# One transfer of x in whole 16 KB rows, behind the row with c, in place of four of 4 KB pieces

### Which function is being tuned?

```python
mod = jax.nn.silu(c) @ w_ada[l] + b_ada[l]
shift1, scale1, gate1, shift2, scale2, gate2 = jnp.split(mod[:, None, :], 6, axis=-1)
u = rms_norm(h, g_mix[l]) * (1.0 + scale1) + shift1
proj = u @ w_in[l]          # queries, keys, values, latents, branch gates
y_a = sliding_window_gqa(...) @ w_br_a[l]
y_b = latent_attention(...) @ w_br_b[l]
merged = jax.nn.sigmoid(gpre_a) * y_a + jax.nn.sigmoid(gpre_b) * y_b
h = h + gate1 * (merged @ w_out[l])
u = rms_norm(h, g_ffn[l]) * (1.0 + scale2) + shift2
f = (jax.nn.silu(u @ w_ffn_gate[l]) * (u @ w_ffn_up[l])) @ w_ffn_down[l]
h = h + gate2 * f
```

### What was edited?

x is loaded by one transfer instead of four, each partition's 16 KB in one piece. The row with c is now issued first, x second, `lane` third. The squares of the first two tiles of x, which ScalarE made ahead of the sigmoids of c, now come behind them, and all squares wait for the whole of x.

```diff
-        x_in = [sem(f"x_in{n}") for n in range(KT // 2)]
+        x_in = sem("x_in")
...
         def _(sp):
-            for k in range(0, KT, 2):
-                sp.dma_start(u[:, k:k + 2, :], x_t[:, k:k + 2, :]).then_inc(x_in[k // 2], 16)
-                if k == 0:
-                    sp.dma_start(first_rows, rows[:, 0:ROW_GATES]).then_inc(c_in, 16)
-                    sp.dma_start(lane[:], per_lane).then_inc(lane_in, 16)
+            sp.dma_start(first_rows, rows[:, 0:ROW_GATES]).then_inc(c_in, 16)
+            sp.dma_start(u[:], x_t).then_inc(x_in, 16)
+            sp.dma_start(lane[:], per_lane).then_inc(lane_in, 16)
             sp.dma_start(gate_rows, rows[:, ROW_GATES:]).then_inc(rows_in, 16)
...
             def square_x(k):
-                if k % 2 == 0:
-                    act.wait_ge(x_in[k // 2], 16)
                 if k >= 2:
                     act.wait_ge(xstat_full, k - 1)
                 nc.scalar.activation(sq[:, k % 2, :], u[:, k, :], ACT.Square).then_inc(xsq_done, 1)
 
             act.preload_act_table_set("sigmoid_and_others")
-            square_x(0)
-            square_x(1)
-
             act.wait_ge(c_full, 2)
             for half in range(2):
                 nc.scalar.activation(csilu[:, half * HALF:(half + 1) * HALF], bank[1 + half][:], ACT.Sigmoid).then_inc(c_sig, 1)
             act.wait_ge(lane_in, 16)
             nc.scalar.activation(ccol[:], lane[:, L_C:L_C + KT], ACT.Sigmoid).then_inc(c_sig, 1)
 
-            for k in range(2, KT):
+            act.wait_ge(x_in, 16)
+            for k in range(KT):
                 square_x(k)
```

### What did one profiled run look like?

One profiled execution on the slowest core, in us unless ns is written; L12 is line 12 of the kernel. 1 busy time (PEld: TensorE's weight loads), 2 busy tenths in 40 slices (PEclk: granted clock), 3 DMA queues, 4 the chain that ended last, 5 costly groups with the idle time before them and its releaser, 6 DMA issues.

```text
span 264.6 us, 2246 instructions; the slowest of 8 cores (261.3 to 264.6 us)
## 1 busy us (share of the span) xinstructions
PE 217.6 (82%) x867; PEld 80.5 (30%) x867; DVE 88.8 (34%) x176; ACT 50.9 (19%) x96; POOL 20.4 (8%) x21
## 2 busy tenths in 40 slices
PE   1998796999999899999647694898877988877785
PEld 0332232344244334566311221232111222211134
DVE  0247999532314848992341203110100020100004
ACT  2344312334543123230200004100000100100000
POOL 2002995000000000000000000000000000000000
PEclk9999599999999999998858887688888888888888
DMA  6999999999999999999999999999999999999991
GB/s 154 269 343 353 325 350 346 305 351 347 339 337 313 331 350 343 334 359 333 333 359 341 342 338 346 311 315 346 342 346 344 341 350 344 338 346 339 324 301 61
DMA packets 14013, 85.93 MB, mean 325 GB/s; under 512 B 1670, under 2 KB 2350, under 8 KB 5681
## 3 DMA queue, kind: packets, MB, share of 16 engines
q1 hardware_dynamic: 13540, 85.27, 95.9%
q0 software_dynamic: 112, 0.27, 0.5%
q10 hardware_dynamic: 350, 0.25, 0.3%
HBM read 85.50 MB, written 0.27 MB: 324 GB/s over the span
## 4 chain that ended last, share of the span: by engine, by line
DMA 52%; PE 29%; DVE 12%; ACT 3%; SPq 2%; issue 1%; DVEq 0%; ACTq 0%
DMA ring<-w_ffn_gate 24%; PE bank L722 15%; DMA ring<-w_down 12%; DMA ring<-w_br 9%; DVE junk L524 8%; DMA ring<-w_ada 7%; PE bank L802 2%; PE bank L803 2%; PE bank L857 1%; PE bank L913 1%; PE bank L914 1%; PE bank L949 1%; PE bank L779 1%; PE bank L938 1%; SPq L304 1%
## 5 line engine op out<-in xcount | busy, mean ns | idle before, releaser
L722 PE MATMUL bank<-ring,u 128*64 128x512 f32 (+2 forms) x288 | 73.9, 639 | 10.6 <-DMA ring<-w_ffn_up 5.1
L524 DVE CUSTOM_DVE_ANT_0 junk<-ring,csilu,lane 128x1024 f32<-128x1024 f32 x32 | 47.0, 1469 | 16.2 <-DMA ring<-w_ada 15.6
L722 PEld LDWEIGHTS bank<-ring,u 128*64 128x64 f32 x288 | 26.1, 152 | 54.8 <-issue 23.4
L722 PE MATMUL bank<-ring,fT 128*64 128x512 f32 (+1 forms) x136 | 25.5, 521 | 7.2 <-DMA ring<-w_down 5.9
L699 DVE TENSOR_TENSOR sg<-sg,bank 128x512 f32<-128x512 f32 (+1 forms) x3 | 1.9, 642 | 52.1 <-ACT sg L501 52.1
L327 POOL TENSOR_TENSOR u<-u,rs 128x512 f32<-128x512 f32 x8 | 17.1, 2172 | 0.1
L503 ACT ACTIVATE fT<-bank 128x512 f32<-128x512 f32 (+1 forms) x3 | 1.7, 563 | 75.3 <-PE bank L1007 75.3
L722 PEld LDWEIGHTS bank<-ring,fT 128*64 128x64 f32 x136 | 9.2, 154 | 22.8 <-DMA ring<-w_down 11.5
L722 PE MATMUL bank<-ring,csb 128*64 128x512 f32 x64 | 15.5, 605 | 0.0
L759 PE MATMUL bank<-ring,u 128*128 128x256 f32 x16 | 6.4, 483 | 5.2 <-issue 2.6
L722 PE MATMUL bank<-ring,oAT 128*64 128x512 f32 x16 | 5.6, 859 | 6.1 <-DMA ring<-w_br 6.1
(11 more groups left out here) (180 smaller groups left out, 185.9 us busy)
## 6 DMA issues: line engine op xcount, KB each, us to landing
ring<-w_ada SPq DMA_DIRECT2D x16, 1024.0 KB, 18.2
ring<-w_down SPq DMA_DIRECT2D x9, 1024.0 KB, 29.4
ring<-w_gate SPq DMA_DIRECT2D x8, 1024.0 KB, 20.7
ring<-w_ffn_gate SPq DMA_DIRECT2D x8, 1024.0 KB, 33.1
ring<-w_ffn_up SPq DMA_DIRECT2D x8, 1024.0 KB, 32.0
ring<-w_ga SPq DMA_DIRECT2D x4, 1024.0 KB, 12.1
ring<-w_gb SPq DMA_DIRECT2D x4, 1024.0 KB, 12.6
ring<-w_br SPq DMA_DIRECT2D x4, 1024.0 KB, 21.6
```

Source lines behind the costliest of these rows:

```text
L524: product = nc.vector.tensor_tensor_reduce(out=junk[:], in0=w[:, n * D:(n + 1) * D], in1=csilu[:], scale=1.0, scalar=bcol[:, b_at + at + k ...
L722: last = mm(dst[half * T:(half + 1) * T, 0:n], left, w[:, half * n:(half + 1) * n], start=start, stop=stop)
```

### How long did it take before?

| | |
|---|---|
| time, median of 3 runs | 265.73 us (265.0 to 268.68) |
| span of the profiled execution (slowest core) | 264.6 us |
| spans of the 8 cores in it | 261.3 to 264.6 us |
| TensorE busy | 217.6 us (82%) |
| VectorE busy | 88.8 us (34%) |
| ScalarE busy | 50.9 us (19%) |
| GpSimd busy | 20.4 us (8%) |
| moved by DMA | 85.93 MB, mean 325 GB/s |
| chain that ended last | DMA 52%, TensorE 29%, VectorE 12% |

### What was predicted before the run?

The weight stream was taken to bound the kernel. About 1 us gained from larger rows, less 0.4 us for x starting later, gave about -0.7 us net, with compute delays absorbed or hidden: 265.0 us, range 263.3 to 267.0 us.

### What happened to the run time?

The edit cost 0.94% of the run time.

Over 20 runs each, the kernel after took 269.32 us in the median against 265.93 us for the kernel before. The ratio of their times is 1.0094, with a 95% interval of 1.0070 to 1.0119: slower, by about 2.5 us (0.0094 x 265.93). The range of the prediction ended at 267.0 us. The medians stand further apart than the ratio says, because the ratio leaves disturbed runs out; the ratio is used from here on.

What follows compares the result with a forecast made beforehand.

Steps and rivals of the forecast that it cites:

- What bounds the kernel: Whole kernel: the weight stream at about 350 GB/s sets the end; early compute matters only if the ring runs dry.
- A faster stream from 16 KB rows, about 1 us, less 0.4 us for the later start: Early load of x: 16 KB rows save up to 3.4 us, about 1 us taken; x starts 0.4 us later; net about -0.7 us.
- The sums finish between 0.5 us earlier and 1.5 us later: Sums over x: c's spreading matmuls move out of the way, but the sums wait for all x and lane, at 9 to 11 us.
- lane: Load queued behind x: the sums over x wait for it as well as for the whole of x, at 9 to 11 us.
- VectorE's 1.08 us to spare absorbs most: VectorE before the next slab of w_ada: its 1.08 us to spare absorbs most of the sums' shift.
- The ring's backlog hides the rest: Ring of weight slabs: its backlog hides from the stream whatever delay VectorE's spare time does not absorb; no separate size given.
- The strongest way to a slower end: x lands near 15 us, conditioning slips some 4 us, slabs are freed late, the stream idles once; kernel takes 268 us.

### Why was the prediction wrong?

The main cause: the first matmul over x now waits until all 2.1 MB of x and, behind it in the queue, lane have landed. It started at 14.90 us instead of 9.34. The sums ended 6.4 us late, and with them the scaling of x; the conditioning, and the issues of weight slabs that wait for TensorE to read older ones, came 4.9 us late. The stream of weights thinned out between 50 and 66 us and ran dry near 90 us. At 98 us it was 0.79 MB behind, 2.3 us of the measured 2.5 us. Two runs show both ends of this. With x in four pieces that were awaited one by one, and lane behind the first, the kernel was back at the time before (ratio 1.0017, 0.9993 to 1.0041). With x in one late transfer, but VectorE and GpSimd relieved of work tied to the end of the sums, it was there as well (0.9981, 0.9951 to 1.0012).

Point by point:

- **What bounds the kernel: right.** The stream does, and the end moves with it. The prediction said that early compute matters only if the ring runs dry. It did.
- **A faster stream from 16 KB rows, about 1 us, less 0.4 us for the later start: not found.** From 2 to 14 us the eight cores moved 278 GB/s on average in the kernel before and 274 in the kernel after. (The two profiled cores alone, 250 and 260 GB/s, would suggest a gain.) The later runs on one chip gave 256 and 256 GB/s with x in four pieces, and 258 and 269 GB/s with x in one transfer, so kernels with the same transfer differ by more than any effect of the rows that could be read off. The 0.4 us by which the stream was ahead at 50 us came after x had landed: at 20 us the stream was still 0.1 MB behind. The prediction read 225 GB/s, the rate of a single microsecond, as the price of small rows. With the rows at 16 KB the stretch stayed slow, so most of it belongs to other things. The Trainium skill, page "Perfetto Trace Analysis", section "DMA Optimizations", tells of gains when transfers grow from 2 KB to 4 or 8 KB; from 4 to 16 KB this case shows none, neither in that stretch (278 and 274 GB/s) nor in the time.
- **The sums finish between 0.5 us earlier and 1.5 us later: wrong, and the first step that failed.** They ended at 28.7 us instead of 22.3, 6.4 us later. The whole of x and lane behind it were expected at 9 to 11 us, with no row that showed a landing; at 225 GB/s x alone would take 9.3 us. The trace of before had the answer: the last piece of x was issued at 3.0 us and took 10.1 us, so the end of x lay near 13.1 us. The new x landed at 13.05 us (1.15 + 11.9), and lane at 14.0 us. Such a rate leaves out that the engines move little in the first 2 us (14 GB/s on the profiled core) and that x shares them: 0.77 of the 2.87 MB moved by 13.1 us were other loads. Before, that didn't matter, because the sums ran along with the pieces. The change took this overlap away. The page "DMA: Bandwidth & Descriptors" of the Trainium skill says, in the section on why a DMA adds 16 to its semaphore, that only the full count means that the data has landed. So one transfer gives one point of release, at its end. The trace agrees: with lane put ahead of the one transfer, ScalarE stood idle for x and began its first square at 13.2 us, as the whole of x landed (1.6 + 11.6), where in the kernel before it began at 6.06 us with the first piece. Four pieces behind one wait for all four cost about as much as the single transfer (1.0070, 1.0033 to 1.0106).
- **lane: counted, but not as a cause.** It landed 12.4 us after its issue behind x, and 2.4 us after it when put ahead. TensorE waits for it before its first matmul over x. With pieces and separate waits, lane at the end brought the full loss back (1.0086, 1.0065 to 1.0107). With lane ahead and x whole, much of the delay stayed (1.0038, 1.0014 to 1.0062). Either wait alone holds the summing of the squares to 14.6 us or later; it began at 10.0 us before and at 15.5 us after.
- **VectorE's 1.08 us to spare absorbs most: wrong in size.** The sums were 6.4 us late, and VectorE waited 6.12 us for TensorE, where it had waited 0.32 us. The last scale of the conditioning came at 54.44 us instead of 49.53.
- **The ring's backlog hides the rest: wrong.** The backlog covered about half of the 4.9 us. In the kernel before SyncE issued the next slabs at 83.77 us, with the engines still busy on older ones (share 0.96 to 1.05 from 86 to 94 us). In the kernel after that issue came at 88.68 us, with next to nothing left to move, and the share from 88 to 90 us fell to 0.10 on the profiled core.
- **The strongest way to a slower end was what happened, but for its start.** It had x landing near 15 us, the sums 4 us late, slabs freed late, the stream idle once, and 268 us. The measured ratio gives 268.4 us. x itself was not late (13.05 us); it was awaited as a whole, with lane behind it at 14.0 us, and the sums ended 6.4 us late. The mechanism was named, and set aside on a wrong landing time.

What stays open: how the loss divides between the weak stretch from 50 to 66 us and the hole near 90 us. The bytes put 0.33 MB of it (ahead by 0.14, then behind by 0.19) in the stretch from 50 to 66 us and 0.60 MB in that from 84 to 98 us, but no run removed one without the other. The run with VectorE and GpSimd relieved does not say how much of the way goes by each of the two. Moving VectorE's work later while GpSimd still waited for a part of it left the kernel as slow as the change (1.0084, 1.0054 to 1.0114).

### What carries over to other kernels?

One transfer in place of several gives up the overlap of loading with the first use, even when its last byte lands no later. So take the landing time of the last piece from the trace and ask who now waits for it. A small load that the first consumer needs goes ahead of a large one in the same queue. In a kernel bound by its stream, a delay of early compute is free only up to the smallest backlog that the ring ever has; look for the moment when an issue waits longest for a slab, and for what was still in flight then.

### What did the runs show of the hardware?

- Rows of 4 or 16 KB made no difference that the runs could tell. x, 2.1 MB, was all there at 13.1 us in four pieces of 4 KB rows and at 13.05 us in one transfer of 16 KB rows, on chips with all eight cores loading.
- The place in the queue decides when a small load lands: lane, 112 KB, took 2.4 us ahead of x, 5.0 and 5.9 us behind the first piece of x, and 10.4 to 12.4 us behind all of x (five kernels).
- After TensorE had stood still (5.7 us before its first matmul in the kernel before, 8.5 us ahead of the matmuls over x in the kernel after), the same matmul took longer. In the kernel after, the first two pairs of products on `sq` took 2.08 us each and the later ones 1.12 us; in the kernel before only the first pair did. The granted clock is 1.00, the level of 2.4 GHz, in both kernels from 9 to 20 us, so it doesn't show where the time went. It made the sums 0.8 us longer (13.8 us from 14.90 to 28.69, against 13.0 us from 9.34 to 22.33).
